# A hybrid decoder layer on one core: the merge stage in two parts, 256 tokens ahead of the experts and 320 tokens among the experts' slots

## What was changed

The merge stage is a class whose work for each engine is a generator of units. It is made twice. `merge_first` runs it for token tiles 0 and 1 (256 tokens) in a stage of its own, with two sets of four banks, and copies what the other tokens need of two operands into the places of x1 and xn2. `experts` runs it again for tiles 2 to 4 (320 tokens) with units of one weight block (256 KB): 8 units ahead of slot 0, units up to 96 spread over 190 slots, and the rest (120 in all) over 92 more. The four groups of scores of the first 16 (tile, head) pairs are made at the start, the others at the odd groups 13 to 31. The weights are loaded in both parts. The ring has 8 buffers. Lines that were moved into the class unchanged are left out below, as are most removed ones.

```diff
+FIRST, LAST = (0, 1), (2, 3, 4)
+FIRST_TOK = len(FIRST) * P
+LAST_TOK = TOK - FIRST_TOK
...
+        def split_part(stack, name, tokens, uk):
+            x_words, w_words = 2 * KD * tokens, 2 * 2 * uk * GRP
+            A.set_upper(stack.enter_context(nc.sbuf_tensor(name, [P, UPPER - x_words - w_words], F32)), UPPER - x_words - w_words)
+            xs = stack.enter_context(nc.sbuf_tensor(name + "_x_split", [P, x_words], F32R))
+            ws = stack.enter_context(nc.sbuf_tensor(name + "_w_split", [P, w_words], F32R))
+            env["xs"] = xs[:, :].rearrange("p (s k t) -> p s k t", s=2, k=KD)
+            env["ws"] = ws[:, :].rearrange("p (r s k c) -> p r s k c", r=2, s=2, k=uk)
...
+        at_kT, at_qT = BASE + NT * H * (DH + 1) + NT * D, BASE + NT * H * (DH + 1) + NT * D + KD * TOK
+        at_xnT, at_yrT = BASE - 2 * KD * TOK, BASE - KD * TOK
+        keys = A.take(2, NKEY, at=3 * D)
+        qpT = A.take(2 * PH, FIRST_TOK, at=at_yrT)
+        flat = lambda t: t.rearrange("p c d -> p (c d)")[:, 0:KD * LAST_TOK].rearrange("p (k t) -> p k t", k=KD)
+        yr_last, hm_last = flat(x1[:, len(FIRST):, :]), flat(xn2[:, len(FIRST):, :])
+        A.top = LOWER
         with ExitStack() as upper:
-            split_upper(upper, "upper5")
-            keys = A.take(2, NKEY, at=3 * D)
-            env["q0"] = A.top
-            qpT = A.take(2 * PH, TOK)
-            A.top = LOWER
+            words = split_part(upper, "upper5", FIRST_TOK, 2)
+            env["junk"] = A.take(D, at=at_kT)
+            env["xn2T"] = A.take(KD, FIRST_TOK, at=at_kT + D)
             retire()
-            merge_norm_and_queries(env, hmT, kT, x1, xn2, qpT, keys)
+            merge_first(env, hmT, x1, xn2, qpT, keys, yr_last, hm_last)
             release()
         A.top = LOWER
-        scores = A.take(NGRP, 2 * NKEY, at=BASE - 2 * KD * TOK)
         with ExitStack() as upper:
-            plain_upper(upper, "upper6")
-            experts(env, x1, xn2, qpT, keys, scores)
+            split_part(upper, "upper6", LAST_TOK, 1)
+            homes = [0, at_kT + KD * LAST_TOK, at_qT, at_qT + 2 * D, at_yrT, at_yrT + 2 * D, at_xnT, at_xnT + 2 * D]
+            env["junk"] = A.take(D, at=2 * D)
+            env["kT_low"] = A.take(KD, LAST_TOK, at=at_kT)
+            experts(env, x1, xn2, qpT, keys, yr_last, hm_last, homes)
...
+class Merge:
+    XG = D // GRP
+    NB4 = GRP // P
+    GATES, BRANCHES, QUERIES = XG * 2, XG * 4, XG * 5
+    NG = QUERIES + 2 * PH // NB4
+    NF = 4
...
+        self.norm_steps = self.m + 3
+    def products(self, g):
+        return self.m if self.BRANCHES <= g < self.QUERIES else self.NB4
...
+    def load(self, sp, g, u):
+        i = self.U * g + u
+        if i >= self.NF:
+            sp.wait_ge(self.lo, i - self.NF + 1)
+        sp.dma_start(self.wf[:, u % self.NF], self.weights[g][:, u * self.UK:(u + 1) * self.UK, :]).then_inc(self.arrived[u % self.NF], 16)
...
+        def split_hi(g, u):
+            act.wait_ge(self.arrived[u % self.NF], 16 * ((U // self.NF) * g + u // self.NF + 1))
+            if u >= 2:
+                act.wait_ge(self.steps, self.unit_done(g, u - 2))
+            elif g:
+                act.wait_ge(self.steps, self.unit_done(g - 1, U - 2 + u))
+            k = slice(u * self.UK, (u + 1) * self.UK)
+            x = self.operand(g)
+            if x is not None:
+                act.activation(self.xs[:, 0, k, :], x[:, k, :], ACT.Copy)
+            act.activation(self.ws[:, u % 2, 0], self.wf[:, u % self.NF], ACT.Copy).then_inc(self.hi, 1)
...
+        for g in range(self.NG):
+            if g == self.BRANCHES:
+                yield
+            if g == self.QUERIES:
+                for s in range(self.norm_steps):
+                    if 1 <= s <= m:
+                        mean_square(s - 1)
+                    if s >= 3:
+                        keep_turned(s - 3)
+                    yield
+                act.wait_ge(self.xn2T_in, 2 * m)
+            for u in range(U):
+                if g == self.BRANCHES:
+                    act.wait_ge(self.merge, self.UK * (u + 1))
+                split_hi(g, u)
+                if u == 1 and 1 <= g <= self.GATES:
+                    gates(g - 1)
+                if u == 1 and g > self.QUERIES:
+                    keep_queries(g - 1)
+                yield
+        keep_queries(self.NG - 1)
...
+        def multiply(g, u):
+            token_major = self.BRANCHES <= g < self.QUERIES
+            pe.wait_ge(self.lo, U * g + u + 1)
+            for j in range(self.products(g)):
+                if u == 0:
+                    free(g, j)
+                for kk in range(self.UK):
+                    k = u * self.UK + kk
+                    for xp, wp in ((0, 0), (0, 1), (1, 0)):
+                        flags = dict(start=k == 0 and xp + wp == 0, stop=k == KD - 1 and xp == 1)
+                        w = self.ws[:, u % 2, wp, kk]
+                        if token_major:
+                            n = rows(self.tiles[j])
+                            ins = pe.matmul(self.bank(g, j)[0:n, :], self.xs[:, xp, k, j * P:j * P + n], w, **flags)
+                        else:
+                            ins = pe.matmul(self.bank(g, j)[:, 0:self.n], w[:, j * P:(j + 1) * P], self.xs[:, xp, k, :], **flags)
+                if u == U - 1:
+                    ins.then_inc(self.steps, 1)
+            if u < U - 1:
+                ins.then_inc(self.steps, 1)
...
+class Pace:
+    def __init__(self, units):
+        self.units, self.done = units, 0
+    def until(self, n):
+        while self.done < n:
+            next(self.units, None)
+            self.done += 1
+    def all(self):
+        for _ in self.units:
+            pass
...
+def merge_first(env, hmT, x1, xn2, qpT, keys, yr_last, hm_last):
+    nc, I, A, bank, sem = (env[k] for k in ("nc", "I", "A", "bank", "sem"))
     xnT, yrT = env["xnT"], env["yrT"]
...
+    branch = [A.take(KD, FIRST_TOK), A.take(KD, FIRST_TOK)]
     g_row = A.take(D)
...
-    kept, moved = sem("p5_kept"), sem("p5_moved")
...
+    first = slice(0, FIRST_TOK)
+    merge = Merge(env, "p5", FIRST, 2, [bank[0:4], bank[4:8]], [bank[2:4], bank[6:8]], xnT[:, :, first], yrT[:, :, first],
+                  hmT[:, :, first], branch, lambda b: qpT[:, b, :], x1, xn2, g_row)
+    moved = sem("p5_moved")
...
+            for g in range(merge.NG):
+                for u in range(merge.U):
+                    merge.load(sp, g, u)
                 if g == 0:
-                    sp.dma_start(x1[:, 0:NCH, :], I["x_prompt"].rearrange("(t p) d -> p t d", p=P)).then_inc(xin, 16)
-                    sp.dma_start(x1[0:NS, NCH, :], I["x_sample"]).then_inc(xin, 16)
-                    sp.dma_start(g_row, I["norm2_row"].broadcast_to([P, D])).then_inc(row, 16)
-            sp.dma_start(keys[:, 0], I["keys1"]).then_inc(moved, 16)
-            sp.dma_start(keys[:, 1], I["keys2"]).then_inc(moved, 16)
...
-            sp.dma_start(xn2[NS:P, NCH, :], xn2[0:NS, NCH, :]).then_inc(moved, 16)
-            sp.wait_ge(moved, 48)
+                    for c in FIRST:
+                        sp.dma_start(x1[:, c, :], I["x_prompt"][c * P:(c + 1) * P, :]).then_inc(merge.xin, 16)
+                    sp.dma_start(g_row, I["norm2_row"].broadcast_to([P, D])).then_inc(merge.row, 16)
+                    sp.dma_start(yr_last, yrT[:, :, FIRST_TOK:]).then_inc(moved, 16)
+                    sp.dma_start(hm_last, hmT[:, :, FIRST_TOK:]).then_inc(moved, 16)
+                    sp.dma_start(keys[:, 0], I["keys1"]).then_inc(moved, 16)
+                    sp.dma_start(keys[:, 1], I["keys2"]).then_inc(moved, 16)
+            sp.wait_ge(moved, 64)
         @block.scalar
         def _(act):
...
+            units = Pace(merge.scalar(act))
+            units.until(merge.BRANCHES * merge.U)
+            act.wait_ge(moved, 64)
+            units.all()
...
+            Pace(merge.vector(dve)).all()
...
+    NROUND = len(FIRST) * G_TILE
+    HEAD, BULK_SLOTS, BULK, REST_SLOTS = 8, 190, 96, 92
...
-    rows_of = 2 * D
-    ring = []
-    while A.top - A.words + rows_of <= A.upper_words:
-        ring.append(A.take(rows_of))
-    g_row = A.take(D, at=rows_of)
-    ring.append(A.take(rows_of, at=0))
-    assert 3 * D + 2 * NKEY <= _WHERE["ones"][0]
-    EARLY = len(ring)
-    q0 = env["q0"]
-    for i in range(2 * PH * TOK // rows_of):
-        ring.append(A.take(rows_of, at=q0 + i * rows_of))
-    norm_junk = A.take(D, at=q0 + 2 * PH * TOK // rows_of * rows_of)
+    scores = A.take(NROUND, 2 * NKEY)
+    g_row = A.take(D)
+    branch = [env["kT_low"], A.take(KD, LAST_TOK)]
+    env["xn2T"] = branch[0]
+    junk = env["junk"]
+    def query(b):
+        return branch[1][:, b, :] if b < PH else branch[0][:, b - PH, :]
+    merge = Merge(env, "p6m", LAST, 1, [bank[2:6]], [bank[2:4], bank[4:6]], env["xnT"][:, :, FIRST_TOK:], yr_last, hm_last,
+                  branch, query, x1, xn2, g_row)
+    UNITS = merge.NG * merge.U + 1 + merge.norm_steps + 1
```

(212 more changed lines are left out.)

175 lines of the change are left out of this document (158 added, 17 removed).

## The computation

```python
def hybrid_layer(x, ...):
    xn = rmsnorm(x, norm1_g)
    ... gate_r, gate_m = split(xn @ w_in)            # y_r, h_m: retention and mLSTM
    br = y_r.astype(dt) @ w_br
    bm = h_m.astype(dt) @ w_bm
    merged = jax.nn.sigmoid(gate_r) * br + jax.nn.sigmoid(gate_m) * bm
    x = x + merged @ w_out
    x = x + peer(rmsnorm(x, norm2_g), w_pq, sub_keys1, sub_keys2, expert_u, expert_v)
    return x, ...
# peer: queries = xn2 @ w_pq (8 heads x 256); two halves scored against 128 keys each;
# top 16 of the 256 best sums per head; for each of the 8*16 experts of a token:
# gelu(xn2 . expert_u[id]) * softmax gate, times expert_v[id], summed. Then the final rmsnorm.
```

## Baseline

| | |
|---|---|
| time, median of 3 runs | 2575.89 us (2571.13 to 2576.97) |
| profiled execution, its own time | 2574.11 us |
| its span | 2572.3 us |
| merge stage (first to last product) | 698.8 to 1088.6 us |
| expert stage, from its first product | 1089.7 us to the end |
| busy share of the span | PE 76%, DVE 56%, ACT 35%, POOL 25% |
| mean granted TensorE clock | 0.787 of full speed |

### Profiler output for the unedited kernel

How to read it: one execution, slowest core, us unless ns; L and a number is a source line. 1 busy time by engine, 2 the same in 40 slices (tenths; PEclk the granted TensorE clock), 3 DMA queues, 4 the chain that set the end, 5 groups by cost and what they waited for, 6 DMA issues and landing times.

```text
span 2572.3 us, 28637 instructions
## 1 busy us (share of the span) xinstructions
PE 1944.3 (76%) x10168; PEld 1002.8 (39%) x10168; DVE 1445.9 (56%) x3282; ACT 896.3 (35%) x2317; POOL 643.9 (25%) x608
## 2 busy tenths in 40 slices
PE   7997799978599998966666766666666666666666
PEld 5775698756499978921111111111111111111110
DVE  3127443177623433176666766667666676666764
ACT  3232132221133214244434344343443434344343
POOL 0005000000000000054444443434444334444441
PEclk9997899989799998977767676766666666666666
DMA  5211422042422221189999999999999999999995
GB/s 158 74 44 63 141 82 66 11 132 97 141 87 82 83 66 60 54 357 421 421 421 421 421 421 421 421 421 421 421 421 421 421 421 422 421 421 421 421 422 244
DMA packets 144785, 699.99 MB, mean 272 GB/s; under 512 B 13329, under 2 KB 42069, under 8 KB 70792
## 3 DMA queue, kind: packets, MB, share of 16 engines
q0 software_dynamic: 82944, 604.02, 56.5%
q1 hardware_dynamic: 61704, 94.23, 11.5%
HBM read 681.28 MB, written 16.66 MB: 271 GB/s over the span
## 4 chain that ended last, share of the span: by engine, by line
DMA 45%; ACT 4%; PE 4%; DVE 3%; issue 1%; POOL 1%; ACTq 0%; POOLq 0%
DMA upper<-in_experts,upper 34%; DMA lower<-in_experts,upper 11%; PE bank L1988 4%; DVE upper L1871 2%; ACT L1936 1%; ACT upper L1947 1%; ACT L1920 1%; ACT upper L1940 1%; POOL upper L1799 1%; DVE lower L1871 0%; ACT upper L1936 0%; POOL lower L1799 0%; DVE lower L1884 0%; ACT L1928 0%; ACT lower L1926 0%
## 5 line engine op out<-in xcount | busy, mean ns | idle before, releaser
L1988 PE MATMUL bank<-upper 64*64 64x512 f32 x2848 | 592.6, 925 | 314.2 <-ACT upper L1947 313.6
L1799 POOL DMA_INDIRECT upper<-in_experts,upper x356 | 371.8, 1044 | 1371.5 <-DVE upper L1853 858.9
L1871 DVE SCALAR_TENSOR_TENSOR upper<-upper,lower 128x1024 f32<-128x1024 f32 x356 | 437.1, 1228 | 288.8 <-DMA upper<-in_experts,upper 288.8
L1988 PE MATMUL bank<-lower,upper 64*64 64x512 f32 x1760 | 366.6, 926 | 183.3 <-ACT upper L1947 183.1
L1988 PEld LDWEIGHTS bank<-upper 64*64 64x64 f32 x2848 | 99.8, 178 | 804.6 <-ACT upper L1947 791.9
L1936 ACT ACTIVATE upper<-upper 128x1 f32<-128x1 f32 x576 | 116.7, 203 | 777.6 <-DVE upper L1871 480.5
L264 PE MATMUL bank<-upper_x_split,upper_w_split 128*128 128x288 f32 x2688 | 363.7, 298 | 23.7 <-DVE upper_w_split L243 23.7
L264 PEld LDWEIGHTS bank<-upper_x_split,upper_w_split 128*128 128x128 f32 x2688 | 363.1, 191 | 24.4 <-DVE upper_w_split L243 13.0
L1871 DVE SCALAR_TENSOR_TENSOR lower<-lower 128x1024 f32<-128x1024 f32 x220 | 269.7, 1226 | 173.3 <-DMA lower<-in_experts,upper 173.2
L261 PE MATMUL bank<-upper_w_split,upper_x_split 128*128 128x512 f32 (+1 forms) x1440 | 334.7, 395 | 12.7 <-DVE upper_w_split L243 12.7
L1799 POOL DMA_INDIRECT lower<-in_experts,upper x220 | 235.3, 1069 | 310.5 <-PE bank L1988 298.3
(11 more groups left out here) (239 smaller groups left out, 1521.0 us busy)
## 6 DMA issues: line engine op xcount, KB each, us to landing
upper<-in_w_in SPq DMA_DIRECT2D x40, 512.0 KB, 3.6
lower<-in_w_in SPq DMA_DIRECT2D x24, 512.0 KB, 3.6
upper<-in_state_C SPq DMA_DIRECT2D x8, 1024.0 KB, 8.0
out_C_s<-upper SPq DMA_DIRECT2D x16, 512.0 KB, 3.5
upper<-in_w_pq SPq DMA_DIRECT2D x16, 512.0 KB, 3.7
upper<-in_experts,upper POOLq DMA_INDIRECT x356, 28.1
upper<-in_state_ret SPq DMA_DIRECT2D x4, 1024.0 KB, 9.2
out_ret_s<-upper SPq DMA_DIRECT2D x4, 1024.0 KB, 4.7
```

The source lines that it names most:

```text
L1799: pool.indirect_dma_start(ring[n % R], None, I["experts"], bass.IndirectOffsetOnAxis(numbers[:, g, k:k + 1], 0)).then_inc(arrived[n % R], 16)
L1871: dve.scalar_tensor_tensor(out=u, in0=u, scalar=1.0, in1=xn2[:, tile_of(g), :], op0=ALU.mult, op1=ALU.mult, accum_out=dots[:, g % 2, k:k + ...
L1988: ins = pe.matmul(sums_of(c)[i][j * QUAD:(j + 1) * QUAD, :], diag[half, n % NDIAG, :], ring[n % R][half, D + j * GRP:D + (j + 1) * GRP], s ...
```

## Forecast, written ahead of the run

The prediction took TensorE to bound the merge stage and DMA the expert stage. Its sum was 2576 - 190 (merge work moved) + 73 (added bytes) + 25 (handoffs and start) = 2484 us, 8 times in 10 between 2440 and 2545 us.

## On the chip

Faster: a run takes 4.0% less time than it did.

The changed kernel takes 2472.72 us, median of 4 runs (2471.53 to 2475.17); the kernel before, in the same comparison, 2576.43 us. The ratio is 0.9602, with a 95% interval of 0.9585 to 0.9618: 4.0% faster, 103.7 us. The forecast was 2484 us in a range of 2440 to 2545.

A forecast was written before the change was run, and what follows sets the result against it.

The forecast's parts named there:

- The first stage falls from 391 to about 200 us: Merge stage, 256 of 576 tokens left: 138 us, 23 us and some 35 us make about 200 us; 190 us leave the path.
- The weights' second load and x: Expert stage, bound by DMA: weights loaded again (29.4 MB) plus 1.3 MB of x, 30.7 MB at 419 GB/s, add 73 us.
- TensorE just fits: First 282 expert slots: TensorE busy 465 + 290 = 755 us at the low clock, against 775 us of DMA.
- the shortfall in the first 190 slots: First 190 expert slots: TensorE does not quite fit, about 545 us of work against 530 us.
- A ring of 8 instead of 13 still covers: Gather ring of the expert stage: 28.1 us to landing is mostly queueing, and 8 buffers still cover about 20 us.
- 25 us for handoffs, empty queues and a later start: Allowance added to the sum for handoffs between three engines, empty queues and a later start: 25 us.
- The strongest way to slower: Expert slots: ring dry 0.2 us each (115 us), low-clock TensorE adds 75 us; about 2650 us; slower given 0.05.

## Review

### Why the prediction was right

The main cause first: the merge work of 320 of the 576 tokens left a stage where TensorE was the limit (busy 375 of 392 us) and the DMA engines ran at 78 GB/s, and went into a stage where the DMA engines are the limit (419 GB/s) and TensorE had room (busy 463 of 702 us). That took 196 us off the path, and the second load of the weights, in the stage that is bound by bytes, took 69 us of it back, most of the 92 us by which that stage grew. Each was tested by a run of its own. With the second part's units all ahead of the slots the kernel took 2636.33 us, slower than the 2577.61 us of before; with 108 of the second part's 112 weight loads left out (28.3 MB fewer) it took 2404.03 instead of 2472.72 us, with the slots still at 419 GB/s.

Point by point:

- *The first stage falls from 391 to about 200 us (190 us).* It fell by 196 us, to 194.4. It had been put together from 138 us for the products with tokens as columns (120 ns each), 23 us for the token-major ones and 35 us for norm, start and bubbles; they took 146.6, 24.9 and 22.9 us. So the products were put 10 us too low and the rest 12 us too high, and that the two nearly cancel is luck. The 120 ns are right at full clock. The mean came to 127 ns because the granted clock is low at the start of the stage and after the norm, as the windows view of these products alone shows:

```profile
core 0: us, PE busy (x) PEld busy (x), PEclk, DMA share, GB/s
700.00:709.00 9.00, 8.36 (x47) 8.36 (x48) 0.62 1.02 374
720.00:760.00 40.00, 39.16 (x325) 38.75 (x323) 1.00 0.59 183
844.00:853.00 9.00, 8.41 (x48) 8.26 (x48) 0.66 0.38 118
860.00:895.00 35.00, 34.30 (x286) 34.10 (x285) 1.00 0.37 121
```

  At 1.00 a product takes 120 ns (34.30 / 286), at 0.62 and 0.66 it takes 175 to 178 ns. In the kernel before, 288 columns take 133 ns at 1.00 (100.00 us for 752 products, 800 to 900 us), so the time goes nearly with the columns.
- *The weights' second load and x, 30.7 MB, cost 73 us at 419 GB/s.* Confirmed: with 28.3 MB of it left out the kernel took 69 us less, 2.43 us per MB, which agrees with the gathers' own 2.39 us per MB (1 / 419 GB/s). The bytes came to 31.7 MB and 75 us; a row of the second norm's weights (0.5 MB) had not been counted in it.
- *TensorE just fits: 755 us against 775 us over the first 282 slots, and not quite in the first 190.* That it fits held, but this term was far off, and the shortfall in the first 190 slots (545 against 530 us) did not come. Up to the 282nd slot, 905 to 1714 us, all of TensorE was busy 586 of 809 us, and up to the 190th 413 of 561 us. The prediction took the slots' own products and the added ones at the low clock seen in the slots of before, 0.68. The added work raised the clock that is granted: 0.89 in the shared slots. (ScalarE's share in the slots of before is 41%, 290.33 of 702 us, and not the 42% of the prediction; nothing hangs on it.) The lines view of the kernel after, first 935 to 1600 us, then 1800 to 2400 us, shows what it does to the slots' own products, which are the same in both (columns: busy us, mean ns of one, idle before and who ended it):

```profile
L2203 PE MATMUL bank<-lower,upper 64*64 64x512 f32 x1912 | 278.2, 669 | 169.7 <-ACT upper L2131 168.9
...
L1783 PE MATMUL bank<-upper_x_split,upper_w_split 128*128 128x320 f32 x924 | 175.1, 344 | 7.3 <-ACT upper L1625 4.4 <-ACT lower L1625 2.5 <-DVE lower L1691 0.3
```

```profile
L2203 PE MATMUL bank<-lower,upper 64*64 64x512 f32 x1900 | 384.8, 904 | 206.9 <-ACT upper L2131 206.7
```

  The expert products of 239 slots (8 records each) took 278.2 us where those of 237 slots later took 384.8: about 106 us given back. Against them stand 175.1 us for 924 of the 1,152 added products of 320 columns and 42 us for the 144 token-major ones in the same 665 us. In this time TensorE waited 170 us for ScalarE's weights, which in turn wait for the dot products. So TensorE was not the second limit that the prediction saw. Two runs show it: with 108 of the weight loads left out, TensorE did the work of 24 more slots from 935 to 1600 us (2104 records of slot products instead of 1912); and with two of the three passes of the added products left out, the kernel took 2468.9 us, 4 us less, and the number of gathers from 965 to 1650 us stayed at 244. The second alone would be weak, for the granted clock went from 0.90 to 0.76 and TensorE's busy time in those 685 us fell by 41 us only.
- *A ring of 8 instead of 13 still covers.* Confirmed: the kernel before with 8 buffers took 2578.39 us, ratio 1.0001 (0.9992 to 1.0011). The same ring with merge work among the slots was not tried against a larger one.
- *25 us for handoffs, empty queues and a later start.* The expert stage grew by 92 us. At 421 GB/s its 31.7 MB more are 75 us, so 17 us remain. The prediction had put the place and about the size right, without saying how it splits. The timeline of GpSimd in the kernel after shows one piece (start, duration, and in brackets the idle time before and its releaser):

```profile
905.87 1.11 POOL L1980 DMA_INDIRECT lower<-in_experts,upper  x1 [662.90 <-DVE upper L2034]
...
912.62 0.94 POOL L1980 DMA_INDIRECT lower<-in_experts,upper  x1 [0.30 <-issue]
933.14 1.68 POOL L1980 DMA_INDIRECT lower<-in_experts,upper  x1 [19.59 <-DVE upper_w_split L1681]
```

  Six gathers go out, and the seventh waits 19.6 us: its buffer is memory that the first eight units still read, and VectorE makes the last of those only after the choice of experts for the second group. The queues run out meanwhile. The DMA view of the first 80 us of the stage, kernel after and kernel before:

```profile
DMA packets 5613, 25.84 MB, mean 323 GB/s; under 512 B 606, under 2 KB 606, under 8 KB 3123
```

```profile
DMA packets 3952, 28.34 MB, mean 354 GB/s; under 512 B 431, under 2 KB 431, under 8 KB 559
```

  These 2.5 MB less are 6 us of the 17. The other 11 us lie in rates of 416 to 418 GB/s instead of 421 over 1,400 us. How they split between the smaller ring, the longer handoffs and the weight loads is not shown. With 108 of the weight loads left out, the stage took 23 us longer than before, of which its 3.4 MB more are 8; of the other 15, 11 lie in its first 80 us (23.57 MB), where no loads fill the hole, and 4 in the rest. That points to the loads for some 7 of the 11 us, but runs of one kernel differ by as much. That a kernel without the hole would gain 6 us was not tried.
- *The strongest way to slower: 0.2 us of an empty ring at each slot, and TensorE at the low clock.* Neither came. VectorE waited for gathers as before (446 us of waits over the stage after, 462 us before), where a dry ring at every slot would have added 115 us; and the clock rose.

The measured time lies 11 us below the forecast: 6 us by the first stage and 8 us by the allowance of 25 us, of which 17 were used, less 2 us for the additional bytes and 2 us by which the merge stage began later. The mechanism was the forecast one: TensorE's work hidden under the gathers, at the price of the bytes. The term for TensorE's busy time was wrong by 169 us (755 against 586) without a trace in the sum, because the engine was not the limit in either case.

In the Trainium skill, TensorE: Matmul & The Clock Gate, section "HAM oscillation — how this bites in real kernels", waits for transfers between short bursts of products put the clock back down each time, and the advice is to restructure the loop "so PE stays warm". The traces here agree in direction only: 0.68 in slots where TensorE waits between bursts, by 0.9 us on average and 3.0 us at most (1760 to 2440 us of the kernel after), and 0.89 where other products fill the waits. Those waits are for ScalarE and not for a transfer, and nothing above was worked out from that section.

### What to carry to other kernels

When one stage is bound by an engine and the next by transfers, ask what of the first the second can carry, and price it by what it adds to the second's own limit: here the bytes of a second weight load (69 us), not the products that moved. Price moved TensorE work at the clock it will have among the new neighbours: where TensorE waits between bursts at the low clock, filling the waits can make the old products faster too (here 669 ns instead of 904). And check what the first gathers of the next stage write over, since memory that the moved work still reads delays them.

### What the runs showed of the hardware

- TensorE's granted clock followed how closely its work stood. In slots with four small products (two records each) and a wait of about 0.9 us before them it was 0.67 to 0.69, a mixture of the two levels (1.2 and 2.4 GHz): single 64x512 records took 589 to 1112 ns, 1057 in the median and 904 on average. With merge products in between it was 0.89 to 0.90, 594 ns in the median and 669 on average; with a third of those products 0.76 and 800 ns on average.
- After a wait of 11 us at the start of the merge stage the 128x256 product took 178 ns at a granted clock of 0.62; from 720 us on, in dense work, 120 ns at 1.00.
- Direct loads beside saturated gathers got through: a 256 KB load landed in 7.2 to 7.9 us (medians) with up to 8 gathers of 1 MB outstanding, where 512 KB took 3.6 us in the stages before, whose DMA engines were not full. Four buffers of 256 KB were enough for them: from 905 to 1760 us ScalarE waited for such a load twice, 4.2 us in all.
- A ring of 8 gathers of 1 MB held 417 to 421 GB/s and the same kernel time as one of 13 (ratio 1.0001, 0.9992 to 1.0011); only the time to landing changed, 15.4 against 28.1 us.
